# Multiplying 32 instead of 64 columns in the doubling levels of a recurrence's inverse

**Profiler page.** How to read it: one execution, slowest core, us unless ns; L and a number is a source line. 1 busy time by engine, 2 the same in 40 slices (tenths; PEclk the granted TensorE clock), 3 DMA queues, 4 the chain that set the end, 5 groups by cost and what they waited for, 6 DMA issues and landing times.

```text
span 2501.5 us, 34091 instructions
## 1 busy us (share of the span) xinstructions
PE 2468.8 (99%) x14237; PEld 2078.9 (83%) x14237; DVE 1539.6 (62%) x1984; ACT 1195.0 (48%) x1593; POOL 151.1 (6%) x173
## 2 busy tenths in 40 slices
PE   9999999999999999999999999999999999999998
PEld 7888778888888888888888978888888888888886
DVE  5556775766556556456566778666546546556565
ACT  6445432565345345344455555555435435344453
POOL 4000324100000000000100000000000000000000
PEclk9999999999999999999999999999999999999999
DMA  8556512655555555565554654446555555565554
GB/s 277 185 182 211 178 31 71 220 194 185 196 185 186 200 186 185 195 191 195 185 198 145 208 168 152 157 167 190 196 187 185 194 193 185 190 195 188 194 192 144
DMA packets 225150, 454.41 MB, mean 182 GB/s; under 512 B 7897, under 2 KB 16407, under 8 KB 223723
## 3 DMA queue, kind: packets, MB, share of 16 engines
q1 hardware_dynamic: 219165, 430.63, 52.6%
q0 software_dynamic: 3936, 18.59, 2.2%
q10 hardware_dynamic: 1902, 3.07, 0.4%
HBM read 446.57 MB, written 2.10 MB: 179 GB/s over the span
## 4 chain that ended last, share of the span: by engine, by line
PE 94%; DVE 3%; ACT 1%; DMA 1%; issue 0%; SPq 0%; DVEq 0%; ACTq 0%
PE psum L325 19%; PE psum L327 19%; PE psum L326 19%; PE psum L903 17%; PE psum L904 9%; PE psum L907 1%; DVE wlo L304 1%; PE psum L1914 1%; PE psum L1923 1%; PE psum L484 1%; PE psum L1240 1%; PE psum L1242 1%; PE psum L1241 1%; PE psum L906 1%; DMA raw<-in_c_w_out 1%; PE psum L2598 0%
## 5 line engine op out<-in xcount | busy, mean ns | idle before, releaser
L304 DVE TENSOR_TENSOR wlo<-raw,whi 128x2048 fp32r<-128x2048 f32 (+1 forms) x243 | 564.9, 2337 | 400.0 <-ACT whi L293 399.5
L293 ACT ACTIVATE whi<-raw 128x2048 fp32r<-128x2048 f32 (+1 forms) x243 | 461.8, 1912 | 419.5 <-DMA raw<-in_w_mlp_down 328.3
L903 PE MATMUL psum<-uTT,whi 128*128 128x512 f32 x1800 | 636.9, 398 | 0.0
L308 DVE SCALAR_TENSOR_TENSOR wlo<-raw,gpre,whi 128x512 fp32r<-128x512 f32 (+1 forms) x656 | 439.7, 735 | 233.0 <-ACT whi L296 232.7
L296 ACT ACTIVATE whi<-raw,gpre 128x512 fp32r<-128x512 f32 (+1 forms) x656 | 411.5, 704 | 213.5 <-DMA raw<-in_w_mlp_up 189.2
L904 PE MATMUL psum<-uTT,wlo 128*128 128x256 f32 x1800 | 505.6, 281 | 0.0
L325 PE MATMUL psum<-whi,uTT 128*128 128x512 f32 (+2 forms) x1216 | 474.8, 390 | 5.3 <-DVE wlo L304 2.7
L327 PE MATMUL psum<-whi,uTT 128*128 128x512 f32 (+2 forms) x1216 | 467.4, 384 | 0.0
L326 PE MATMUL psum<-wlo,uTT 128*128 128x512 f32 (+2 forms) x1216 | 466.9, 384 | 0.0
L903 PEld LDWEIGHTS psum<-uTT,whi 128*128 128x128 f32 x1800 | 338.2, 188 | 82.5
L327 PE MATMUL psum<-whi,hTl 128*128 128x512 f32 x1024 | 398.5, 389 | 0.0
(11 more groups left out here) (398 smaller groups left out, 1763.4 us busy)
## 6 DMA issues: line engine op xcount, KB each, us to landing
raw<-in_w_mlp_up SPq DMA_DIRECT2D x128, 1024.0 KB, 5.4
raw<-in_w_mlp_down SPq DMA_DIRECT2D x128, 1024.0 KB, 5.1
raw<-in_ab_w_in SPq DMA_DIRECT2D x48, 1024.0 KB, 5.3
raw<-in_w_ple_gate SPq DMA_DIRECT2D x32, 1024.0 KB, 5.1
raw<-in_c_w_in SPq DMA_DIRECT2D x24, 1024.0 KB, 5.3
raw<-in_ab_w_out SPq DMA_DIRECT2D x16, 1024.0 KB, 5.3
raw<-in_c_w_out SPq DMA_DIRECT2D x16, 1024.0 KB, 5.2
raw<-in_c_w_in SPq DMA_DIRECT2D x12, 736.0 KB, 4.4
```

The costliest lines, as they stand in the source:

```text
L293: act.activation(whi[:, q, :, 0:n], raw[:, q, :, 0:n], ACT.Copy).then_inc(hi_ready, 1)
L304: dve.tensor_tensor(wlo[:, q, :, 0:n], raw[:, q, :, 0:n], whi[:, q, :, 0:n].bitcast(F32), ALU.subtract).then_inc(lo_ready, 1)
L308: last = dve.scalar_tensor_tensor(out=wlo[:, q, k, 0:n], in0=raw[:, q, k, 0:n], scalar=gpre[:, gain, 4 * q + k:4 * q + k + 1], in1=whi[:, ...
L903: pe.matmul(o, whi[:, q, k, c], uTT[:, :, kk, :], start=(kk == 0), stop=False)
```

**Timings so far.**

- measured, median of three runs: 2505.54 us
- span of the profiled execution: 2501.5 us
- PE busy: 2468.8 us (99%)
- PEld, the weight loads: 2078.9 us (83%)
- DVE busy: 1539.6 us (62%)
- ACT busy: 1195.0 us (48%)
- stage of the inverse's levels: about 345 to 421 us after the span's start
- L1914, first product of a level, 10 times 32 matmuls: 640 records
- L1923, second product of a level, 10 times 32 matmuls: 640 records

**Reference program.**

```python
def step(S, inp):
    r_t, w_t, k_t, v_t, a_t, b_t = inp
    sa = jnp.einsum('bhvk,bhk->bhv', S, a_t)
    S = S * w_t[:, :, None, :] + sa[..., None] * b_t[:, :, None, :] + v_t[..., None] * k_t[:, :, None, :]
    y = jnp.einsum('bhvk,bhk->bhv', S, r_t)
    return S, y
S0 = jnp.zeros((B, H, N, N), jnp.float32)
_, ys = lax.scan(step, S0, xs)
```

**Change tried.** In a level's first product the moving operand and the output are cut to the first half of every block of `2 << li` columns, in the second product to the second half. Each is 32 columns of 64, in 16 runs of 2 columns at level 1 and in one run of 32 at level 5. The weights stay 64x64, the number of matmuls stays, and what VectorE reads and writes stays.

```diff
+    def level_cols(x, li, k):
+
+        return x.rearrange("p (j c) -> p j c", c=2 << li)[:, :, k << li:(k + 1) << li]
+
     def level_y_pe(pe, tt, li):
...
         for p, s_, h_ in lockstep():
-            last = pe.matmul(bank[b + s_][half(h_), p * CH:(p + 1) * CH], MT[tt][half(h_), 8 * s_ + p, :],
-                             Ti[tt][half(h_), 8 * s_ + p, :], start=True, stop=True)
+            last = pe.matmul(level_cols(bank[b + s_][half(h_), p * CH:(p + 1) * CH], li, 0), MT[tt][half(h_), 8 * s_ + p, :],
+                             level_cols(Ti[tt][half(h_), 8 * s_ + p, :], li, 0), start=True, stop=True)
         last.then_inc(sem(f"y1_{tt}"), 1)
 
     def level_d_pe(pe, tt, li):
...
         for p, s_, h_ in lockstep():
-            last = pe.matmul(bank[b + 2 + s_][half(h_), p * CH:(p + 1) * CH], Y1[tt][half(h_), 8 * s_ + p, :],
-                             TTi[half(h_), tt, 8 * s_ + p, :], start=True, stop=True)
+            last = pe.matmul(level_cols(bank[b + 2 + s_][half(h_), p * CH:(p + 1) * CH], li, 1),
+                             Y1[tt][half(h_), 8 * s_ + p, :], level_cols(TTi[half(h_), tt, 8 * s_ + p, :], li, 1),
+                             start=True, stop=True)
         last.then_inc(sem(f"dl{tt}"), 1)
```

**After the run.** The kernel now needs 0.71% more time.

The changed kernel takes 2524.52 us (median of four runs, 2518.69 to 2526.45), the kernel before 2505.26 us in the same comparison: a ratio of 1.0071, with a 95% interval of 1.0059 to 1.0083. That is slower by about 18 us by the ratio and 19 us by the medians, outside the range of the forecast (2497 to 2514 us).

What follows compares the result with a forecast made beforehand. TensorE was taken to bound the stage of the levels, its products held by weight loads as much as columns. Only half a microsecond, partly hidden, would be saved, so no change to speak of: 2505 us, range 2497 to 2514 us.

Steps and rivals of the forecast that it cites:

- the clock's term: TensorE's granted clock in the stage of the levels: no change counted in the 2505 us, a fall named only as a risk.
- path to slower: Half-column level products leave the clock low for about seven of twenty: 12 us added, about 2518 us; slower by over 0.2%: 0.19.
- rival: The low-clock case for the level products: seven of twenty slowed, 12 us added, about 2518 us; slower by over 0.2%: 0.19.
- No gain from fewer columns: Level products: loads and columns bind at about the same pace, so 58 ns for each pair stay about 58.
- Half a microsecond from shorter last matmuls: Each level product's last matmul gets shorter: an estimated 27 ns times 20, half a microsecond, part of it hidden behind VectorE.
- VectorE's turns: In the 85 us chain of the levels VectorE holds a few per cent, so product savings would mostly reach the end.

**Why the prediction was wrong.**

The main cause: with 32 columns in place of 64 the granted clock of TensorE fell to its lower level in the stage of the inverse's levels, while the narrower products were no shorter at full clock. In the profiled execution of the changed kernel the clock stood at 0.51 from 374.3 to 402.1 us and fell three more times, 20.4 us short of a full clock in all, against 1.7 us before; the span grew by 15.5 us and the measured time by about 18 us. Moving all 64 columns again in the same short runs took the kernel to 2504.17 us beside 2505.08 us for the kernel before, with one fall of 3.44 us left.

**The step that failed: the clock's term, put at nothing.** The forecast of 2505 us was a sum in which a product keeps its pace and the clock stays as it was. A lower clock was named, but only as a path to slower, and slower as a whole had a chance of 0.19. The runs showed in its place 18.7 us more missing from a full clock than before. The forecast gave no reason why the clock should stay. It had one fall before it, 3.6 us behind line 1890 (128 columns of weights, 2 moving columns), and drew nothing more from it than the price of a rival. In the changed kernel the clock fell ahead of that line: it went down at about 375 us, during the second of two 32-column products with a wait for VectorE between them, and line 1890 came six microseconds later, at half clock already (3.52 us for 1.89). Nor is that line enough for a fall: in the kernel before it also ran at 351.03 us, and the clock was 1.00 from 351 to 355 us.

**No gain from fewer columns: right, and for its reason.** The forecast held that a level product is bound by its weight loads as much as by its columns, so that the 58 ns to a pair of matmuls stay 58. It took this from the duration of loads, 191 ns with 128 columns of weights and 135 ns with 64, which makes 56 ns for 64 columns. At full clock the second product of level 1 took 1.84 us for 64 records after the change and 1.86 us before, 0.6 ns less to a pair. A fixed pace of 29 ns for each record is ruled out as the reason: line 1944 of the kernel before, which uses four quadrants at once, gets through 62 records in 0.93 us, 15 ns each. Nor is it a pace that takes no account of the weights: line 1890 needs 118 ns to a record, with twice the columns of weights and 2 moving columns.

The Trainium skill, TensorE: Matmul & The Clock Gate, section LDWEIGHTS (loading the stationary operand), says that a load's time goes by the columns of the weights and not by their rows. The trace of the kernel before agrees: loads of 128 columns lasted 186 ns with 64 rows (line 2404) and 190 ns with 128 rows (line 2598), against 135 ns for 64 rows and 64 columns.

**Half a microsecond from shorter last matmuls** (an estimate of 27 ns each; half of the forecast's own 56 ns is 28): too small to be seen beside what the clock took.

**VectorE's turns: more than "a few per cent".** The level products' three VectorE lines hold about 10 of the 85 us of the chain before (5.0, 3.0 and 2.0 us). That didn't decide the outcome, but it is where some 2 us of the lost clock went unseen.

**The rival's size: about two thirds.** The forecast's path to slower had seven of twenty products on a low clock and 12 us. In the profiled execution seven products took about 3.2 us or more and one took 2.58 us, so the count was near. What was missing in the sum is the rest of the engine's work in those stretches, which slows as well: the 2-column matmuls lost 1.63 us (3.52 against 1.89), and the product of `x_first_pe`, 64 columns wide as ever, took 3.35 us for 61 records against 1.80 before.

**Where the loss sits.** Here are lines from the chains of waits on which the comparison rests, first of the kernel before:

```profile
369.91 2.11 PE psum L1914 x63
...
384.45 0.76 DVE TTi L2294
...
385.23 1.26 DVE Ti L2280
...
388.61 1.80 PE psum L1934 x61
...
390.48 0.93 PE psum L1944 x62
391.41 1.84 PE psum L1969 x31
...
401.38 2.04 PE psum L1923 x63
...
429.23 0.44 PE psum L395 x4
```

Then of the changed kernel:

```profile
371.48 2.09 PE psum L1918 x63
...
403.11 1.80 PE psum L1974 x31
...
416.13 2.02 PE psum L1927 x63
...
444.77 0.33 PE psum L395 x3
```

The changed kernel is 1.6 us late at the fourth level's first product (371.48 against 369.91 us), 11.7 us late at the first matmuls of `u_pe` (403.11 against 391.41 us), 14.8 us late at a second product of tile 1 (416.13 against 401.38 us), and 15.5 us late when the transposes of line 395 begin (444.77 against 429.23 us), which is all of the span's growth. The four steps follow the four stretches of low clock; between them the lag holds to within 0.1 us.

Seven products were picked from the long stretch: the six in it and the one just ahead. With these seven widened again and thirteen left narrow, the kernel took 2508.12 us, and in the traced run, the shortest, the long stretch was at full clock; with those seven alone narrow it took 2514.30 us, with a clock of 0.51 from 373.4 to 401.1 us and full elsewhere in the stage. So it counts where the narrow products stand, not only how many there are.

**What stays open.** That the clock falls where narrow products follow each other with little wide work between fits these runs, but what sets the moment of a fall isn't shown. Nor does it fall by the same amount in each execution. The four timed runs of the changed kernel spread over 8 us, and their mean granted clocks over the span go along: 0.991 at 2518.69 us, 0.989 at 2524.12 and 2524.93 us, 0.987 at 2526.45 us. Which falls made up the slower ones was not traced; the profiled run was the shortest of the four.

**What to carry to other kernels.**

Before taking columns out of a matmul, look at what its weight load costs alone: a line of the same kernel with almost no moving columns shows it, and where load and stream are equal, as here, fewer columns save nothing (1.84 us against 1.86). Then look at the granted clock of the stretch, and give the clock a term of its own in the sum. Here the one short fall in the profile before could have been taken as a hint, though no run shows that such a fall foretells others. Columns that add nothing to the result can still be worth moving: taking them out cost this kernel about 18 us, and putting them back gave the time back. Count in such a fall everything that the engine does in it, not only the lines that were changed.

**What the runs showed of the hardware that was not expected.**

The busy share in the profile didn't show the trouble: in the longest fall PE was busy for 27.45 of the 27.76 us and its weight loads for 27.30 us, while the granted clock was 0.51. The Trainium skill, TensorE: Matmul & The Clock Gate, section What's actually happening, says that the gate follows how busy the engine has been of late. The trace can't confirm that by its busy column, which stood at 99% in this stretch while the clock was low.

Weight loads slow with the clock as matmuls do: 16 loads and matmuls with 128 columns of weights and 2 moving columns took 1.89 us at full clock and 3.52 us at half, 118 and 220 ns each. So in this stage, bound by loads, a fall of the clock cost nearly its full factor: 1.86 times the time.

Operands in runs of 2 to 32 columns cost nothing that the runs show, for the moving side and for the output in PSUM: with all 64 columns in such runs the ratio to the kernel before was 0.9999 (0.9989 to 1.0008).
